# One block for the normal projection, the compression and the prompt attention of a mixed prompt and decode trunk

## The edit

The three blocks become one, with no barrier inside. The query products and the turned position rows run inside the sixth slab's products (behind its first and second token tile), and their evictions beside them. The gate's sigmoid, the squares of the last keys and the gate's turned product move beside and behind `hidden(0)`. The transposes of the prompt's keys and their casts go ahead of `hidden(1)`; `outputs(1)` goes between the scores of the first and second attention unit. The page numbers of the second page load are read into registers ahead of its wait. Several buffers move so that their lives may overlap; the load of the prompt's segments now waits for the sixth slab, and the two bias tables and the second phi weights load in another order. The first split of the following projection moves by one group of the sample attention.

```diff
--- before.py
+++ after.py
-            q_st = [r.take("q_st", [128, 4, TP], F32R), at("q_st", [128, 4, TP], F32R, WHI1)]
+            q_st = [r.take("q_st", [128, 4, TP], F32R), at("q_st", [128, 4, TP], F32R, WHI0)]
-            BT = [at("BT", [128, BTW], F32, E2 + 8192 + 4 * BTW * n) for n in range(2)]
+            BT = [at("BT", [128, BTW], F32, r.at + 4 * BTW * n) for n in range(2)]
-            S2 = [at("seg_prompt", [32, 16, 128], F32, place) for place in (WHI0, WLO1)]
+            S2 = [at("seg_prompt", [32, 16, 128], F32, place) for place in (WHI1, WLO1)]
-            kw_mv = [[at("kw_mv", [128, 32 + TP], F32R, MIX + 4 * 4 * T + 4 * (32 + TP) * (2 * part + g)) for g in range(2)] for part in range(2)]
+            kw_mv = [[at("kw_mv", [128, 32 + TP], F32R, RAW0 + 4 * (32 + TP) * (2 * part + g)) for g in range(2)] for part in range(2)]
-            ksq = r.take("k_sq", [128, 5, 2, HD])
+            ksq = [r.take("k_sq", [128, 5, 2, HD]), at("k_sq", [128, 5, 2, HD], F32, MIX)]
...
-            def load_pages(sp, st):
-
-                for b in range(16):
-                    page = sp.value_load(pt[0:1, 16 * st + b:16 * st + b + 1], min_val=0, max_val=n_pool - 1)
+            def page_numbers(sp, st):
+                return [sp.value_load(pt[0:1, 16 * st + b:16 * st + b + 1], min_val=0, max_val=n_pool - 1) for b in range(16)]
+
+            def load_pages(sp, st, pages):
+
+                for b, page in enumerate(pages):
                     src = a["cache_cmp_kv"][bass.ds(page, 1), 0].rearrange("o (m j) k g d -> (o m) j (k g d)", j=16)
                     sp.dma_start(S[st][8 * b:8 * b + 8, :, :], src).then_inc(s_in[st], 16)
```

SyncE, end of the first block and on:

```diff
+                    pages = page_numbers(sp, 1)
                     sp.wait_ge(w_lo_ready, 6)
-                    load_pages(sp, 1)
-                    sp.wait_ge(rv_out, 16)
+                    load_pages(sp, 1, pages)
+                    sp.wait_ge(raw_out, 16 * 9)
+                    sp.wait_ge(slab_done, 6)
+                    for kv in range(2):
+                        src = o["cmp_p"][0, 0, :, kv].rearrange("(m j) g d -> m j (g d)", j=16)
+                        sp.dma_start(S2[kv][:, :, :], src).then_inc(s2_in[kv], 16)
+                    sp.wait_ge(seg_a, 4)
+                    sp.wait_ge(seg_d, 4)
+                    load_bias(sp, 0)
+                    sp.wait_ge(bt_in, 16)
+                    load_bias(sp, 1)
+                    sp.wait_ge(bt_in, 32)
+                    sp.wait_ge(hid_done, 2)
+                    load_w1(sp, 1)
+                    sp.wait_ge(g_sig, 1)
+                    sp.dma_start(gate_dram, gp[0:NS, 4, :]).then_inc(gate_out, 16)
```

ScalarE, behind the last head_root of the projection:

```diff
+                    for n in range(4):
+                        act.wait_ge(q_t, n + 1)
+                        for g in range(2):
+                            last = act.copy(q_st[g][0:64, n, :], ps[64 * g:64 * g + 64, n, :])
+                        last.then_inc(q_ev, 1)
+                    act.wait_ge(q_t, 5)
+                    act.copy(peT[:, :, :], ps[:, 7, 0:32].rearrange("p (a b) -> p a b", a=2)).then_inc(peb_ready, 1)
+                    regroup(act.copy, act, 0, 0, seg_a)
...
+                        if n == 2:
+                            taken(n, 3)
+                            regroup(act.copy, act, 3, 0, seg_a)
+                            act.wait_ge(zq_taken, 6)
+                            act.activation(gp[:, :, :], zq[:, :, 1280:1304], ACT.Sigmoid).then_inc(g_sig, 1)
+                            head_squares(act, 2)
+                            head_root(act, 2)
+                            hidden(0)
+                            continue
...
+                    act.wait_ge(seg_d, 6)
+                    for n in range(2):
+                        act.wait_ge(q_t, 6 + n)
+                        for g in range(2):
+                            for half in range(2):
+                                last = act.copy(k_mv[n][0][g][64 * half:64 * half + 64, :], ps[64 * g:64 * g + 64, n, :])
+                        last.then_inc(q_ev, 1)
...
+                    hidden(1)
...
+                    exps(0)
+                    act.wait_ge(c_done, 2)
+                    act.copy(vc[:, 0:2, :], ps[:, 6, 0:256].rearrange("p (a b) -> p a b", a=2))
+                    act.copy(vc[0:32, 2, :], ps[0:32, 6, 256:384]).then_inc(vc_done, 1)
```

TensorE:

```diff
-                    products_tok(pe, st_nsa, 2, 1, 2)
...
-            with nc.Block() as block:
...
+                    def query_rows(tok):
+                        if tok == 1:
+                            pe.wait_ge(n_done, 1)
+                            pe.wait_ge(zq_taken, 5)
+                            pe.wait_ge(small_ev, 12)
+                            for hh in range(4):
+                                for qt in range(4):
+                                    last = pe.matmul(ps[:, hh, 128 * qt:128 * qt + 128], q_of(qt, hh, 128), flip[:, :], start=True, stop=True)
+                                last.then_inc(q_t, 1)
+                        if tok == 2:
+                            pe.wait_ge(c_in, 80)
+                            for kv in range(2):
+                                pe.transpose(ps[:, 7, 16 * kv:16 * kv + 16], pe_rows[:, kv, :], ident[0:16, 0:16]).then_inc(peb_ps, 1)
+                            for hh in range(4):
+                                last = pe.transpose(ps[:, 7, 256 + 64 * hh:256 + 64 * hh + 64], q_of(4, hh, NS), ident[0:NS, 0:NS])
+                            last.then_inc(q_t, 1)
+                    products_tok(pe, st_nsa, 2, 1, 2, query_rows)
...
                     segments(2)
+                    pe.wait_ge(zq_taken, 6)
                     hidden(0)
+                    pe.wait_ge(g_sig, 1)
+                    pe.matmul(ps[:, 6, 384:480], flip[:, :], gp[:, 0:4, :].rearrange("p t n -> p (t n)"), start=True, stop=True).then_inc(gpr_ps, 1)
                     segments(3)
                     outputs(0)
                     segments(4)
+                    segments(5)
                     pe.wait_ge(kc_ready, 2)
...
                     last.then_inc(kc_t, 1)
-                    segments(5)
-                    hidden(1)
                     pe.wait_ge(n_done, 3)
+                    pe.wait_ge(ev_d, 12)
+                    pe.wait_ge(ev_a, 12)
                     for n, c0 in enumerate((768, 1024)):
...
                     last.then_inc(q_t, 1)
-                    outputs(1)
...
                     hidden(1)
...
+                    pe.wait_ge(k_low, 2)
+                    pe.wait_ge(kc_low, 1)
+                    pe.wait_ge(kn_ready, 1)
                     for u in range(2):
                         scores(u, "selected")
                         scores(u, "others")
+                        if u == 0:
+                            outputs(1)
```

VectorE:

```diff
+                    dve_chain(dve, dve.memset(qbd[:, :, :], 0.0))
+                    for n in range(4):
+                        dve.wait_ge(q_ev, n + 1)
+                        for g in range(2):
+                            last = dve.tensor_tensor(q_st[g][64:128, n, :], ps[64 * g:64 * g + 64, n, :], q_st[g][0:64, n, :].bitcast(F32), ALU.subtract)
+                        last.then_inc(q_lo, 1)
...
+                    regroup(dve.tensor_copy, dve, 0, 1, seg_d)
+                    dve.wait_ge(rv_out, 16)
...
+                    take_last(st_nsa, 2, 1, 5 * NSA_W)
...
+                        if n == 2:
+                            head_sums(dve, 2)
+                            head_scale(dve, 2)
+                            dve.wait_ge(gpr_ps, 1)
+                            dve.tensor_copy(flat(gpr[:, :, :]), ps[:, 6, 384:480]).then_inc(gpr_sb, 1)
```

The next block, the first split of the following projection:

```diff
-                        if grp == 1:
-                            act.wait_ge(so_ready, 1)
+                        if grp == 2:
+                            act.wait_ge(so_ready, 2)
                             split_hi(act, *follow(st_rw["base"]))
```

More of the change, by code:

```diff
@@ L1055, in head_scale @@
                     dve.tensor_tensor(z, z, gb, ALU.mult).then_inc(n_done, 1)
+            r = Region(E2)
+            onat = r.take("onat", [128, 4, 512])
+            sS = [r.take("s_slc", [128, TP]) for _ in range(2)]
+            sW = [r.take("s_win", [128, TP]) for _ in range(2)]
+            sC = [r.take("s_cmp", [128, 32]) for _ in range(2)]
+            mx = r.take("mx", [128, 2, 3])
+            den = r.take("den", [128, 2, 3])
+            PTs = r.take("PTs", [128, 4, 128])
+            assert r.at <= TB + 4 * 2 * 8 * 290
@@ new lines, in even_mixer @@
+            r = Region(TB + 4 * 2 * 8 * 290 + 2 * 4 * BTW)
+            PTw = r.take("PTw", [128, 4, 128])
+            PTc = r.take("PTc", [32, 128])
+            s_ready, s_taken, p_ready, pt_ready, pt_act, pt_dve, o_ready, o_taken, m_ready = (sem(x) for x in (
+                "s_ready", "s_taken", "p_ready", "pt_ready", "pt_act", "pt_dve", "o_ready", "o_taken", "m_ready"))
```

(201 more changed lines are left out.)

414 lines of the change are left out of this document (75 added, 339 removed).

## What the kernel has to compute

```python
def nsa_rwkv_mixer(h, li, P, st):
    z = jnp.einsum('btd,de->bte', h, P['w_in_even'][li])
    q, k_c, v_c, k_s, v_s, k_w, v_w, gates, z_rwkv = jnp.split(z, offs, axis=-1)
    q = rms_norm(q.reshape(b, t, NSA_HEADS, HEAD_DIM), P['q_norm'][li])
    k_s = rms_norm(kvh(k_s), P['k_norm'][li, 1])
    k_w = rms_norm(kvh(k_w), P['k_norm'][li, 2])
...
def nsa_attend(q, gates, k_cmp, v_cmp, k_slc, v_slc, k_win, v_win, q0, w0, chunk, banded, phi, rel_bias):
    pe, w1, w2, kn_cmp = phi
    kc = rms_norm(compress(k_cmp, pe[0], w1[0], w2[0]), kn_cmp)
    vc = compress(v_cmp, pe[1], w1[1], w2[1])
...
    # body, per chunk of queries: three softmax branches
    s_c = jnp.einsum('bcgqd,bngd->bcgqn', q, kc).astype(jnp.float32) * scale
    s_s = jnp.einsum('bcgqd,bcgkd->bcgqk', q, k_sel).astype(jnp.float32) * scale
    s_w = jnp.einsum('bcgqd,bwgd->bcgqw', q, kw).astype(jnp.float32) * scale
    g = jax.nn.sigmoid(gate.astype(jnp.float32))
    o = g[..., 0:1] * o_c + g[..., 1:2] * o_s + g[..., 2:3] * o_w
```

## Where the time went without the edit

| | |
|---|---|
| median of 3 runs | 1802.03 us (1798.56 to 1810.36) |
| the profiled execution | 1804.27 us, span 1802.5 us |
| TensorE busy over the span | 1735.9 us (96%) |
| VectorE busy over the span | 801.6 us (44%) |
| ScalarE busy over the span | 538.1 us (30%) |
| barrier behind the projection | about 113 us into the span |
| barrier ahead of the prompt attention | about 188 us into the span |

### Its profile

How to read it: one execution, slowest core, us unless ns; L and a number is a source line. 1 busy time by engine, 2 the same in 40 slices (tenths; PEclk the granted TensorE clock), 3 DMA queues, 4 the chain that set the end, 5 groups by cost and what they waited for, 6 DMA issues and landing times.

```text
span 1802.5 us, 35936 instructions
## 1 busy us (share of the span) xinstructions
PE 1735.9 (96%) x15660; PEld 1655.0 (92%) x15660; DVE 801.6 (44%) x1633; ACT 538.1 (30%) x913; POOL 700.7 (39%) x286
## 2 busy tenths in 40 slices
PE   6989898889999999999999999999999999999998
PEld 6977687578878999999999999999999999999998
DVE  5261885315524446644502455433356545024531
ACT  5232664336232223322211222322223222112221
POOL 2200000122222114565634565656565655345641
PEclk9989998999999999999999999999999999999999
DMA  5540520431101002222133212322222222332223
GB/s 152 126 63 24 173 95 29 136 110 49 43 19 50 4 3 75 93 71 94 54 88 98 90 62 74 101 93 72 94 86 78 80 85 59 88 106 77 63 73 95
DMA packets 159420, 140.84 MB, mean 78 GB/s; under 512 B 16186, under 2 KB 154974, under 8 KB 158878
## 3 DMA queue, kind: packets, MB, share of 16 engines
q1 hardware_dynamic: 159262, 138.53, 26.0%
HBM read 132.62 MB, written 10.02 MB: 79 GB/s over the span
## 4 chain that ended last, share of the span: by engine, by line
PE 71%; DVE 0%; POOL 0%; issue 0%; ACT 0%
PE ps L310 60%; PE ps L2062 8%; PE ps L2742 1%; PE ps L2498 0%; PE ps L2734 0%; PE ps L2725 0%; PE ps L2730 0%; PE ps L502 0%; PE ps L2569 0%; PE ps L551 0%; DVE group_norm L3104 0%; PE ps L499 0%; PE ps L500 0%; POOL p_diag L2841 0%; POOL k_by_seq L2831 0%
## 5 line engine op out<-in xcount | busy, mean ns | idle before, releaser
L271 POOL TENSOR_TENSOR w_lo<-w_raw,w_hi 128x2048 fp32r<-128x2048 f32 (+3 forms) x107 | 453.9, 4242 | 756.2 <-ACT w_hi L265 756.1
L310 PE MATMUL ps<-h_hi,w_hi 128*128 128x288 f32 x1792 | 385.0, 296 | 0.0
L310 PE MATMUL ps<-h_hi,w_lo 128*128 128x288 f32 x1792 | 384.5, 295 | 0.0
L310 PE MATMUL ps<-h_lo,w_hi 128*128 128x288 f32 x1792 | 384.3, 295 | 0.0
L265 ACT ACTIVATE w_hi<-w_raw 128x2048 fp32r<-128x2048 f32 (+3 forms) x108 | 188.4, 1744 | 481.9 <-PE ps L310 434.4
L310 PEld LDWEIGHTS ps<-h_hi,w_hi 128*128 128x128 f32 x1792 | 287.4, 188 | 0.3
L310 PEld LDWEIGHTS ps<-h_hi,w_lo 128*128 128x128 f32 x1792 | 287.2, 188 | 0.0
L310 PEld LDWEIGHTS ps<-h_lo,w_hi 128*128 128x128 f32 x1792 | 287.1, 188 | 0.0
L310 PE MATMUL ps<-g_hi,w_hi 128*128 128x288 f32 x704 | 151.6, 296 | 0.0
L310 PE MATMUL ps<-g_lo,w_hi 128*128 128x288 f32 x704 | 151.0, 295 | 0.0
L310 PE MATMUL ps<-g_hi,w_lo 128*128 128x288 f32 x704 | 151.0, 295 | 0.0
(11 more groups left out here) (511 smaller groups left out, 2946.3 us busy)
## 6 DMA issues: line engine op xcount, KB each, us to landing
w_raw<-in_ffn_up SPq DMA_DIRECT2D x44, 1024.0 KB, 5.1
w_raw<-in_ffn_down SPq DMA_DIRECT2D x16, 768.0 KB, 4.8
w_raw<-in_w_in_odd SPq DMA_DIRECT2D x12, 1024.0 KB, 5.1
w_raw<-in_ffn_down SPq DMA_DIRECT2D x16, 640.0 KB, 4.4
w_raw<-in_w_in_even SPq DMA_DIRECT2D x7, 1024.0 KB, 5.3
w_raw<-in_w_in_even SPq DMA_DIRECT2D x6, 872.0 KB, 10.0
BT<-rv SPq DMA_DIRECT2D x8, 520.0 KB, 4.0
seg<-in_cache_cmp_kv SPq DMA_DIRECT2D x32, 128.0 KB
```

The costliest lines, as they stand in the source:

```text
L271: pool.tensor_tensor(slab_view(wlo[slot], st), slab_view(raw[slot], st), slab_view(whi[slot], st).bitcast(F32), ALU.subtract).then_inc(w_l ...
L310: last = pe.matmul(ps[:, bank + 2 * j + half, 0:HT], w[slot][:, c:c + 128], x[:, xs + t, half * HT:(half + 1) * HT], start=(t == 0 and n = ...
```

## Forecast, written ahead of the run

TensorE was taken to bound the kernel, starved at the two barriers. The terms 7.7 - 1 - 1 + 7.5 + 1 gave about 14 to 15 us gained: 1787 us, range 1780 to 1797.

## Timing with the edit

New time over old: 1.0046, so close to no change.

The changed kernel takes 1815.82 us (median of 10 runs, 1810.27 to 1818.61); the kernel before took 1809.4 us in the runs beside it (10 runs, 1798.56 to 1815.49). The ratio is 1.0046, with a 95% interval of 1.0028 to 1.0064: slower by half a per cent, some 8 us, where 15 us less were forecast. The profiled execution of the changed kernel took 1817.19 us, with a span of 1815.4 us; the two profiled spans are 12.9 us apart, as the profiled execution of the kernel before (1804.27 us) is one of its faster ones.

The account below looks back on a forecast made before the run.

Parts of the forecast that it names:

- Elsewhere nothing that matters moves.: Outside the two barriers, where TensorE is starved, the prediction expected no change that matters; it gave no size.
- The prompt's segments end the wait in the first stretch, behind fewer pages.: Sixth slab's end to first phi layer: segments' load takes 7 to 8 us, not 13.8; phi starts at 128, 7.7 us gained.
- The middle loses 1 us: Ahead of the second phi layer: turned keys and gate product add 1.8 us, one wait shrinks about 1 us.
- the barrier ahead of the attention gives 7.5 us: From second phi layer's end to first attention transpose: 11.5 us shrink to about 4 us, 7.5 us gained.
- its first units 1 us: First attention units: run at full clock, 1 us more gained.
- The attention loop and the later stages keep their times.: Attention and after: times unchanged; the next projection's first split moves later but stays ahead of its use.
- The strongest way to a longer time: Segments' load stays at 13.8 us, clock stays low into phi, new waits delay bias tables or gates: 1804 us; slower 0.04.

## Afterwards

### Why the prediction was wrong

The prediction said 1787 us, with a gain of 14 to 15 us; the kernel became half a per cent slower, with a ratio of 1.0046. **The main cause is the order in which the page numbers are read.** The change reads all 16 numbers of a page load before it sends the first transfer. With that alone put into the kernel before, it took 1822.11 us, 0.92% more; with that alone taken out of the changed kernel, it took 1792.37 us, 0.8% less than the kernel before. The order of the reads is thus worth some 23 us in the merged kernel, and it turns a gain of about 14 us into a loss of about 8. In the traces the attention starts 22.7 us later with the early reads (204.5 against 181.8 us, and 190.6 before the change).

Step by step:

1. *"Elsewhere nothing that matters moves."* This step failed. The prediction looked at the two barriers and put the new way to read page numbers at nothing, without naming it. The early reads act on both page loads, on the first one 80 us ahead of the first barrier. The reads hold the first transfer back from 33.4 to 42.0 us, the fourth weight slab is behind the pages in the same queue, and it lands at 77.0 instead of 67.1 us. TensorE waits 10.8 us for it, and then runs for some ten microseconds at a granted clock of 0.53, so that the fifth slab's outputs come 13.0 us late. The Trainium skill, page "DMA: Bandwidth & Descriptors", section "Queues, rings and completion order", says that each DMA engine takes the descriptors of a ring in their order. By that rule what the slab has on the engines that carry the pages comes behind them, and the trace agrees: issued 3.7 us sooner, it landed 9.9 us later. The reads then hold back the second page load by another 7.9 us. With only the first load read page by page again, the changed kernel took 1802.73 us (ratio 0.9975), and with both 1792.37 us, so each load's early reads cost 10 to 13 us.

2. *The prompt's segments end the wait in the first stretch, behind fewer pages.* This step failed too. The pages themselves end it; the copy of the prompt's segments, at 132.5 us before the change and at 152.4 after it, waited for no load in either. The prediction priced the rounds that read the pages by their evictions, 2.2 us each, and put the wait for the pages at nothing. The load of the prompt's segments, for which it had 7 to 8 us, took 10.0 us with the reads as before and 19.0 us in the changed kernel, behind the same pages. The pages take about 34 us from the first issue to their use, whether the issues last 21.4 us (34.7 us in all), 7.2 us (34.6 us) or, with no numbers to read, 5.4 us (34.9 us). In the kernel before, issued at 93.3, they were used at 128.0, and the wait on them was only 2.5 us, with the query products and their evictions in the time ahead of it. The change moves that work into the sixth slab and so lays the wait bare: 8.1 us of TensorE with the reads as before, 17.1 us with the reads ahead. With the second pages replaced by one transfer of as many bytes over all partitions (fixed pages, so half of the compressed keys are of other data), the first phi layer started at 124.3 us, 11.4 us sooner than in the kernel before, where the prediction had 7.7; with the true page loads and reads as before, at 132.1, 3.6 us sooner; in the changed kernel at 155.6, 19.9 us later.

3. *The middle loses 1 us, the barrier ahead of the attention gives 7.5 us and its first units 1 us.* This was right in kind and close in size. From the start of the first phi layer to the first attention transpose the prediction had 48.5 us; 55.0 us became 48.9 us in the changed kernel and 49.7 us with the reads as before.

4. *The attention loop and the later stages keep their times.* Right: 1611.9 us of the span lie behind the first attention transpose before the change and 1610.9 us after it. A cost of the later split of the next projection's first slab does not show in this sum, and no run changed that split alone.

5. *The strongest way to a longer time: the segments' load stays slow and the new waits give back the rest, 1804 us.* It named a DMA in the right stretch, but it left out the weight slab, and took the load of the segments for what the pages in front of it do; 1804 us is well short of 1815.82.

That the measured 0.992 with the reads put back is the ratio that the prediction's sum would give is luck. There the phi layer began 3.6 us sooner and not 7.7, and the trace has 8.8 us of gain ahead of the attention, where the sum had about 13.

Why does a page load take 34 us for 2 MB? Because it goes as 16 transfers of 128 KB to 8 partitions each: 61 to 66 GB/s in the windows, with 0.49 to 0.53 of the 16 DMA engines busy. With fixed pages in place of those from the table, and so no number to read, it still took 34.9 us. The same bytes as one transfer to 128 partitions moved at 385 to 418 GB/s with 0.91 to 0.97 busy. The Trainium skill, page "DMA: Bandwidth & Descriptors", section "Why a DMA increments its semaphore by 16 and not by 1", lets a transfer use the largest number of engines up to 16 that divides the outer sizes, which for 8 partitions is 8; half of the engines busy agrees. The Trainium skill, page "SBUF — State Buffer", section "Door 1: The DMA port swizzle", has groups of four neighbouring partitions share a port, at 27.2 GB/s each; 8 neighbours then reach two ports, an estimate from that page of 54 GB/s. The windows show a little more than that, and the measurement decides. No run here separates the two, as the engines, the partitions and the size of a transfer changed together.

### What to carry to other kernels

The page reads that stood between the transfers were free here, as the transfers were slower than the reads; put ahead of the first transfer they delayed all that was behind it in the queue, the next weights too. So judge such a change by when the first transfer goes out and when the last byte lands, not by how long the issues take. And before work is moved out from in front of a wait, look what else ends there: a wait of 2.5 us may be a transfer of 34 us whose rest was hidden behind that very work.

### What was not expected of the hardware

- 16 transfers of 128 KB to 8 partitions each took 33.6 to 36.1 us from the first issue to the use of the data, with 61 to 66 GB/s in the windows; one transfer of the same 2 MB to 128 partitions landed 8.1 us after its issue, at up to 418 GB/s.
- A register read from the page table costs SyncE 0.5 to 0.9 us of issue time: 16 issues take 21.2 us with the reads between them and 8.8 us (first load) or 7.2 us (second) without, and 16 reads put ahead of the first issue hold it back by 8.7 us.
- A wait that was 10.1 us longer than before went with outputs 13.0 us later: the granted clock was 0.78 in the ten microseconds that hold most of the wait and 0.53 in the next ten.
